# Extra TensorE products, read by nobody, in front of waits in the mixers of a four-layer streaming encoder

### Which function is being tuned?

```python
def even_mixer(h, ...):                      # layers 0 and 2
    z = h @ w_in                             # 1024 -> 1536
    a = gelu(z[..., :1024])
    u, v = a[..., :512], layer_norm(a[..., 512:])
    ya = u * gating(v)
    yb = einsum("ntgc,gcd->ntgd", pool(z[..., 1024:]), b_pool_w) * b_scale
    return concatenate([ya, yb]) @ w_out
def odd_mixer(h, ...):                       # layers 1 and 3
    z = h @ w_in                             # 1024 -> 2560
    c_in = z[..., :512] * sigmoid(z[..., 512:1024])
    c = silu(layer_norm(causal_dwconv31(c_in) + c_conv_b))
    d = gate_b * causal_dwconv3(gate_c * xt) # the other three parts of z
    return concatenate([c, d]) @ w_out
for layer in range(4):
    x = x + mixer(rms_norm(x))
    x = x + square(relu(rms_norm(x) @ w_ff1[layer])) @ w_ff2[layer]
```

### Which lines change?

A new helper `spin` issues `count` products of 128x128 by 128x512 into a bank that the next real product overwrites (it has start=True). Their operands are the constant matrix of ones and the first 512 columns of the slab OA, for which the helper waits first. It is called at four places, behind the wait for the bank and in front of the wait for the data: 8 products before the norm sums of the mixers of even layers with j >= 3; 4 and 8 before the pooling products g = 2 and g = 3 of tiles j > 0; 6 before the convolution groups g = 1, 2, 3 of tiles j > 0, and g = 0 and 2 of tile 0; 32 before the first product of the feed-forward part of even layers. That makes 96 in an even layer and 84 in an odd one, 360 in all.

```diff
+        def spin(b, name, count):
+
+            s = slab_wait(name)
+            w.wait_ge(ONE, "ones")
+            for _ in range(count):
+                pe.matmul(PS(b), lhsT=ones[:], rhs=RAfull(s, 0), start=True, stop=True)
...
             b = newbank(key, AEV, (l, which, "ln", j))
+            if which == "mix" and l % 2 == 0 and j >= 3:
+                spin(b, (l, "OA"), 8)
             w.wait_ge(ONE, "ones")
             w.wait_ge(PAD, (l, which, j, KC - 1))
...
                 b = newbank((l, "poolw", j, g), AEV, (l, "yb", j, g))
+                if j > 0 and g >= 2:
+                    spin(b, (l, "OA"), 4 * g - 4)
                 w.wait_ge(DMX, (l, "pooled", j, g))
...
             take(4 + g, AEV, (l, "cv", j, g))
+            if j > 0 and g > 0 or j == 0 and g % 2 == 0:
+                spin(4 + g, (l, "OA"), 6)
             w.wait_ge(SHIFT[t % 2], (l, j, g))
...
                         b = newbank((l, "1", p, j, c), AEV, (l, "relu", p, j, c))
+                        if l % 2 == 0 and (p, j, c) == (0, 0, 0):
+                            spin(b, (l, "OA"), 32)
                         for k in range(KC):
```

### What did one profiled run look like?

How to read it: one execution, slowest core, us unless ns; L and a number is a source line. 1 busy time by engine, 2 the same in 40 slices (tenths; PEclk the granted TensorE clock), 3 DMA queues, 4 the chain that set the end, 5 groups by cost and what they waited for, 6 DMA issues and landing times.

```text
span 3404.6 us, 46049 instructions; the slowest of 8 cores (3391.4 to 3404.6 us)
## 1 busy us (share of the span) xinstructions
PE 3033.1 (89%) x15576; PEld 1448.9 (43%) x15834; DVE 1657.2 (49%) x2752; ACT 953.2 (28%) x1626; POOL 658.6 (19%) x555
## 2 busy tenths in 40 slices
PE   2587999999777999999988779999987789999996
PEld 1233444444333444444443344554543344455453
DVE  2676433334354684333347654333344459534345
ACT  1443211112363331111225431111225433211123
POOL 2453100000342230000115530000014214000013
PEclk8788999999998999999998989999998899999998
DMA  8003130230523031230230040330342412033012
GB/s 188 29 1 51 25 50 8 43 50 1 104 82 72 13 50 21 30 50 9 43 64 2 1 66 10 50 50 1 50 71 82 96 21 43 8 50 50 1 38 99
DMA packets 115249, 151.13 MB, mean 44 GB/s; under 512 B 21328, under 2 KB 79568, under 8 KB 114768
## 3 DMA queue, kind: packets, MB, share of 16 engines
q0 software_dynamic: 76864, 96.85, 19.0%
q1 hardware_dynamic: 38160, 51.32, 5.1%
HBM read 227.20 MB, written 17.02 MB: 72 GB/s over the span
## 4 chain that ended last, share of the span: by engine, by line
PE 73%; DVE 9%; DMA 6%; issue 4%; POOL 4%; ACT 2%; another core or an unknown queue 1%; SPq 0%; DVEq 0%; POOLq 0%; ACTq 0%
PE ps L591 30%; PE ps L609 30%; PE ps L442 6%; PE ps L523 3%; POOL acc L1398 3%; DVE h_sb L939 3%; DMA ws<-cscr 2%; PE ps L512 2%; DMA cscr<-ws 2%; PE ps L453 1%; PE ps L534 1%; DVE x_sb L947 1%; POOL ws L1445 1%; DMA ring<-btab 1%; DVE ws L1031 1%
## 5 line engine op out<-in xcount | busy, mean ns | idle before, releaser
L591 PE MATMUL ps<-h_sb,ring 128*128 128x512 bf16 (+4 forms) x5039 | 1044.4, 366 | 32.1 <-ACT nrs L664 23.0
L609 PE MATMUL ps<-ws,ring 128*128 128x512 bf16 (+4 forms) x5025 | 1038.0, 364 | 5.1
L947 DVE TENSOR_TENSOR x_sb<-ps,x_sb 128x512 f32<-128x512 f32 (+4 forms) x880 | 520.2, 648 | 782.8 <-PE ps L609 681.9
L874 ACT ACTIVATE ws<-ps 128x512 f32<-128x512 f32 (+4 forms) x640 | 362.3, 567 | 1530.1 <-PE ps L591 1461.0
L591 PEld LDWEIGHTS ps<-h_sb,ring 128*128 128x128 bf16 x5120 | 503.6, 98 | 563.7 <-issue 35.3
L609 PEld LDWEIGHTS ps<-ws,ring 128*128 128x128 bf16 x5120 | 500.9, 98 | 529.5 <-issue 0.2
L1307 DVE TENSOR_TENSOR ws<-ws 128x512 bf16<-128x512 f32 (+4 forms) x640 | 414.7, 656 | 510.2 <-ACT ws L874 509.3
L442 PE MATMUL ps<-h_sb,ring 128*128 128x512 bf16 (+6 forms) x2198 | 481.3, 376 | 100.0 <-ACT ws L721 44.4
L442 PEld LDWEIGHTS ps<-h_sb,ring 128*128 128x128 bf16 x2240 | 221.9, 100 | 351.0 <-issue 133.6
L1378 POOL DMA_DIRECT2D ring<-w_ff x64 | 52.7, 825 | 1539.1 <-PE ps L591 1270.6
L1398 POOL TENSOR_TENSOR acc<-acc,sqb 128x512 f32<-128x512 f32 (+5 forms) x240 | 294.4, 1227 | 110.4 <-ACT sqb L647 84.8
(11 more groups left out here) (113 smaller groups left out, 1154.2 us busy)
## 6 DMA issues: line engine op xcount, KB each, us to landing
ring<-w_ff POOLq DMA_DIRECT2D x64, 1024.0 KB, 10.6
ws<-cscr SPq DMA_DIRECT2D x40, 543.0 KB, 4.8
ring<-w_in_odd POOLq DMA_DIRECT2D x10, 1024.0 KB, 15.3
x_sb<-xin SPq DMA_DIRECT2D x4, 2048.0 KB, 19.9
yT<-ws SPq DMA_DIRECT2D x32, 256.0 KB, 2.2
ring<-w_in_even POOLq DMA_DIRECT2D x6, 1024.0 KB, 14.4
cscr<-ws SPq DMA_DIRECT2D x40, 136.0 KB
ring<-w_out_even POOLq DMA_DIRECT2D x4, 1024.0 KB, 29.0
```

What stands on the lines that cost most here:

```text
L591: ins = pe.matmul(PS(b, n), lhsT=RA(s, k, c % 4), rhs=hs(k, c0, n), start=(k == 0), stop=(k == KC - 1))
L609: ins = pe.matmul(PS(bs[o - o0], n), lhsT=RB(s, k % 4, o), rhs=ACTB(k, n), start=(k == 0), stop=(k == KC - 1))
L874: act.activation(out=RT(q, n), in_=PS(bank[(l, "1", p, j, c)], n), func=AF.Relu).then_inc(*AEV.inc((l, "relu", p, j, c)))
L947: dve.tensor_tensor(out=xs(o, c0, n), in0=PS(bank[(l, *name, "mm", j, o)], n), in1=xs(o, c0, n), op=ALU.add).then_inc(*XUP.inc((l, *name, ...
```

### How fast was the old version?

| what | before |
|---|---|
| median of 3 runs | 3401.86 us (lowest 3400.84) |
| profiled execution, its own time | 3406.17 us |
| span of its slowest core | 3404.6 us (all cores 3391.4 to 3404.6) |
| TensorE busy | 3033.1 us, 89% of the span |
| VectorE, ScalarE, GpSimd busy | 1657.2, 953.2, 658.6 us |
| mean granted TensorE clock, by core | 0.953 to 0.959 |
| share of the chain that ended last: PE, DVE, DMA, POOL | 73%, 9%, 6%, 4% |

### What happened to the run time?

The edit hardly moved the run time (+0.24%).

| what | before | after |
|---|---|---|
| median of 11 runs | 3403.14 us | 3411.59 us |
| ratio to before | | 1.0024, 95% interval 1.0014 to 1.0035 |
| profiled execution, its own time | 3406.17 us | 3408.99 us |
| span of its slowest core | 3404.6 us | 3407.4 us |
| TensorE busy | 3033.1 us | 3109.1 us |

A forecast was written before the change was run, and what follows sets the result against it. TensorE bounds the feed-forward parts; DVE, GpSimd and transfers pace the mixers. Even layers gain 10 us each, odd 8.5, together 37; about two thirds, 25 us, reach the end: 3377 us, range 3355 to 3400.

The forecast's parts named there:

- The clock falls behind a wait, and filling the wait keeps it: Mixers: behind waits of a few microseconds TensorE's clock falls from 2.4 to 1.2 GHz for part; extra products fill these waits.
- About two thirds reach the end: Whole kernel: of 37 us gained over four layers, 25 us (0.7%) reach the end, as other engines and transfers stay as slow.
- the 1.7 us behind each pooling wait: Even layers' mixers: four tiles each gain about 1.7 us from filled pooling waits, part of 10 us a layer.
- the 17 us forecast: Odd layers: about seven slowed convolution groups gain 1.6 us each, less some 3 us at shorter waits: 8.5 us a layer.
- The 2.6 us of the first feed-forward products: Even layers: the first 64 feed-forward products should take about 8 us instead of 10.56, a gain of 2.6 us.
- The norm products, "about 1 us net": Even layers: the two norm products gain about 1 us net; one has a 0.91 us wait for 1.8 us of extra products.
- The way to the other side: Mixers: waits shift instead of filling, and half of the 79 us of extra products stands before ready work: about 3440 us.

### Why was the prediction wrong?

The forecast was 3377 us, 25 us faster, in a range of 3355 to 3400 us; the kernel took 3411.59 us, 0.24% slower (0.14 to 0.35%). The main cause is one place: the 32 products in front of layer 2's feed-forward part stand behind the wait that they were to fill. With the whole change layer 2, from its first product to the first second-stage feed-forward product, takes 272.0 us in place of 265.2. With these 32 products put in alone it takes 271.4, and with only the feed-forward products left out of the change 265.5. The kernel's own time is less sharp: the 32 products alone gave a ratio of 1.0024 (1.0002 to 1.0046), to which, in the profiled execution, a granted clock of 0.81 at the start of layer 0's feed-forward part had added 8 us on two cores, and the change without feed-forward products 1.0018 (0.9998 to 1.0037).

**The clock falls behind a wait, and filling the wait keeps it.** Right, and the extra products in front of the pooling products fit: put in alone, they left 1.1 us of a wait of 3.5 us. With the whole change the V products, right behind the pooling, are busy for 79.4 us in place of 92.3, and the convolution for 84.6 in place of 94.8. The Trainium skill ("TensorE: Matmul & The Clock Gate", section "What's actually happening") says that the throttled clock is the default and that activity releases it. The trace agrees: with a wait of 14 us filled by 56 products the granted clock stayed at 1.00 (2.4 GHz), and with the wait left empty it was 0.50 (1.2 GHz) when TensorE began again.

**"About two thirds reach the end."** This is the step that failed for the expected gain. The prediction added up 37 us of TensorE time and let 25 of them reach the end of the kernel. In the even mixers the 1.7 us behind each pooling wait do not reach it: with the pooling products alone, 2.6 us came off the V products of one tile of layer 2, the next wait for VectorE's addition grew from 3.40 to 5.81 us, and the tile took 52.83 us for 52.46. Leaving out half of the V products, 14 us of TensorE a layer, changed layer 2 by 0.9 us and the kernel not at all (1.0003, 0.9988 to 1.0017), while taking 10.9 us of norm multiplications from VectorE made layer 2 9.4 us faster (the kernel 0.9949, 0.9932 to 0.9966). VectorE works 24 us without a gap (from 1898.0 to 1922.4 us on core 0) while TensorE makes the V products and half of the output products, and TensorE's wait is what is left over. Behind that wait it is different: the other half of the output products ran at the lower clock (9.36 us for 32 on core 0 before, where 7.07 is the time at full clock), and VectorE then waited 6.46 us for ScalarE's copy of the Z products that follow them and feed the pooling. By the trace these are on the path. In the whole change eight extra products at the lower clock (3.57 us) stand in front of them in one such tile, and no run speeds them up by themselves. In the odd layers, of the 17 us forecast (seven groups at 1.6 us less 3 us is 8.2 a layer, put down as 8.5) at most some 2 came: with the convolution products they took 716.9 to 718.3 us together in four kernels, and 716.9 to 722.2 in five that did not touch them.

**The 2.6 us of the first feed-forward products.** This is the step that failed for the sign. The size was right, 8.00 us for 10.56, and the cost in front was put at nothing, as if the 32 products fell into the wait of 13.41 us. But that wait is for the output bank. It ends with ScalarE's root of a norm sum, and ScalarE reads the sum from the very bank that the next product takes. The helper is called behind the wait for the bank, so all 32 products, 9.59 us, start only then, at half clock (0.50 granted). With 56 products ahead of that wait, in another bank, layer 2 took 263.2 us, 2.0 less than before. Neither data nor weights were missing: VectorE had written the values that the first feed-forward products read at 1906.6 us on core 0, 95 us before these began at 2002.2, and the 56 products, which waited for the same weights, began at once. So another bank for the first feed-forward products might take away the wait itself; no run tries it. In layer 0 the norm sum lies in another bank than the one that the first feed-forward product takes, and there the products did fall into the wait: on core 4 they leave 4.27 us of it, where it was 9.62.

**The norm products, "about 1 us net".** Wrong sign: the eight extra products in front of each sum delay it. The sums for tiles 3 and 4 are taken in tiles 2 and 3: the first has no wait to fill, and in front of the second TensorE waits for the bank, not for the sum. Both sums come later, and VectorE with them: after the change it waits 2.19 us on core 0 for ScalarE's root in the stretch that had no gap before. Layer 2 took 1.4 us more with these products alone, a little above the 0.3 us between two kernels that do not differ there.

**The way to the other side** named waits that shift instead of filling, which is what happened; its price, 3440 us for half of the products in front of ready work, was far too high. In the even layers only layer 2's 32 products and the 32 at the norm sums stood in front of ready work, and the odd layers lost nothing.

What is not settled: how much layers 0, 1 and 3 give or cost. They differ by some 3 us from core to core and from run to run, which is as much as the norm and convolution products may be worth there. So layer 2's 6.8 us are shown, and that they are all of the kernel's 8 us is not.

### What carries over to other kernels?

Before pricing idle time that is to be filled, find what ends it, and whether that moves when the engine in front gets faster: here the waits behind the sped-up products belonged to VectorE's chain, so a faster TensorE only waited longer. And look at which of two waits the filler stands behind, and whether the one for the bank need be there at all; a filler behind the wait for its own output bank is paid in full, and the trace shows that as idle time in front of the filler itself.

### What did the hardware show that was not expected?

VectorE's eight norm multiplications of 128x512 took 5.39 us in one tile before and 8.42 us in the same tile after. Before, VectorE was there first, and the addition of GpSimd beside it took 4.93 us where most take 1.3 us:

```profile
1916.06 4.93 POOL L1398 TENSOR_TENSOR acc<-sqb 128x512 f32<-128x512 f32 x1 [11.03 <-ACT sqb L647]
```

After, VectorE ran from 1905.18 to 1913.60 us, and three additions of GpSimd fell between its eight operations. In the kernel whose norm multiplications were cut to 32 columns the same work stood once beside GpSimd's additions and once not (layer 2, core 0):

```profile
1881.21 5.66 DVE L941 SCALAR_TENSOR_TENSOR h_sb<-x_sb,ptab_sb,nrs 128x32 bf16<-128x32 f32 x8
...
1929.98 1.39 DVE L941 SCALAR_TENSOR_TENSOR h_sb<-x_sb,ptab_sb,nrs 128x32 bf16<-128x32 f32 x8
```

The first eight ran while GpSimd made five additions (1879.27 to 1886.67 us), the second eight while GpSimd made none: 4.3 us more for the same work. In the kernel before, eight multiplications of 288 columns beside additions of GpSimd (1896.29 to 1905.03 us) took 8.60 us, where eight of 512 columns took 5.39.

The Trainium skill ("SBUF — State Buffer", section "Summary: rules for kernel authors") says that when VectorE reads two operands from SBUF while GpSimd reads it, the second to issue is blocked until the first is done. The traces fit that, with GpSimd held in the one case and VectorE in the others; that the block is the mechanism, and not another, no run here isolates.
